# Adaptation sums as rows, the last post norm, three layer norms and the router by token halves, and the affine step folded into the next block's scale

### What does this kernel compute?

```python
c_act = silu(c)
mod = c_act @ mod_w[i] + mod_b[i]          # 6144 numbers a layer: shift, scale, gate, twice
x = x + (1 + g_f) * rms_norm(y, norm_ffn_post[i])
...
u  = h  * (1 + sc1) + sh1                  # second block: latent, and context with its own c_ctx
uc = hc * (1 + mc[1]) + mc[0]
h = layer_norm(alpha * h + g1 * mixer(u), ln_g[l, 0], ln_b[l, 0])
h = layer_norm(alpha * h + g2 * channel_mix(h * (1 + sc2) + sh2), ln_g[l, 1], ln_b[l, 1])
```

### Which lines change?

- **Blocks in DIRECT** (0 to 3, 8, 24 to 27) aren't multiplied by DVE. PE takes the D chunk in the ring as the streaming side: per part k four products, each with 128 of the 512 columns, into one of four groups of 32 PSUM partitions. The weights are 32 columns of `mod_cols`, zero but for silu(c) in one of them, so that block d lands in one row of the group; the context's column stands 16 further, and both come out at once.
- **The other 39 blocks** keep DVE's multiplication; PE's sum over partitions now has `mod_acc` as the streaming side and 32 weight columns with ones in one.
- `mod_read` adds the bank into `mod_rows`; when a layer is complete, `mod_turn` (PE) turns the rows into columns, once, and `mod_turned` (DVE) adds the bias. Layer 0 is turned twice.
- `ident` and `ones` move from the constants to the vectors. ACT's queue carries vectors and x alone, each with its own semaphore; the constants go on SP's queue behind the first seven chunks. The first norm's scale is made behind the norm.
- **Last post norm** by halves: `last_norm_by_half`. H for the latent tokens and HCX for the context's replace HC, and the KV products of the latent tokens are made apart from the context's.
- **Layer norms 0 to 2** by halves: `layer_norm_by_half`. mixout, down2 and hyout end with `split_end`, the FFN and Hyena's first four products begin with `split_begin`. H is made from the normalised X by one ACT step whose scale is ln_g(1 + sc) and whose shift is ln_b(1 + sc) + sh; the affine step on X (`affine`) comes behind it on ACT, for layer norm 2 only behind the first expert's gather.
- **Hyena's filters** come behind Hyena's first four products, in two groups, and the stream's tiles move with them.
- **Router:** logits, tokens and top two by halves; the first half's stand between the steps of the second half's norm.

```diff
+DIRECT = {0, 1, 2, 3, 8, 24, 25, 26, 27}
+MOD_ENDS = [3, 11, 23, 35, 47]
...
             def mod_sum():
...
-                eng.wait_ge(s.sem(f"used{c % RING}"), c // RING + 1)
-                n = 8 if 24 <= d < 28 else 4
...
-                for q in range(n):
-                    acc = mod_acc[:, d % 2, :] if q < 4 else R[:, 512 * (d % 2):512 * (d % 2) + 512]
-                    mm(b[:, q:q + 1], acc[:, (q % 4) * P:(q % 4 + 1) * P], ones[:, 0:1],
-                       signal="product_ready" if q == n - 1 else None)
+                row = 11 - d % 12
+                if d in DIRECT:
+                    eng.wait_ge(s.sem(f"landed{c % RING}"), 16 * (c // RING + 1))
+                    w = ring[:, c % RING, :]
+                    for k in range(KT):
+                        for q in range(4):
+                            at = k * 512 + q * P
+                            mm(b[32 * q:32 * q + 32, 0:P], one_row((0 if d < 24 else KT) + k, row), w[:, at:at + P],
+                               k == 0, k == KT - 1, "product_ready" if k == KT - 1 and q == 3 else None)
+                    read.append(c)
+                else:
+                    eng.wait_ge(s.sem(f"used{c % RING}"), c // RING + 1)
+                    for q in range(4):
+                        mm(b[32 * q:32 * q + 32, 0:P], one_row(2 * KT, row), mod_acc[:, d % 2, q * P:(q + 1) * P],
+                           signal="product_ready" if q == 3 else None)
+
+            def mod_turn(i):
+
+                b = bank("modturn", i)
+                eng.wait_ge(*drained("mod", MOD_ENDS[i]))
+                turn(b[:, 0:P], mod_rows[:, MOD_ENDS[i] // 12 % 2, :], signal="product_ready")
...
-            eng.wait_ge(s.sem("consts_loaded"), 48)
-            for _ in range(4):
-                mod_sum()
+            eng.wait_ge(s.sem("mod_cols"), 3)
+            mod_sum()
+            mod_sum()
             col_sums("ssq", 0, SQ, "sq_ready", 0)
+            mod_sum()
+            mod_sum()
+            mod_turn(0)
...
             feed_forward(1, 12, 24)
-            col_sums("ssq", 7, SQ, "sq_ready", 4)
+            split_end("down1", 2, HID, FT, {4: lambda: half_sum("ssq_first", 7, 0, 13)})
...
             for a in range(2):
                 b = bank("poolp", a)
                 for k in range(KT):
-                    eng.wait_ge(s.sem("h_ready"), 33 + k)
...
+                    if a == 0 and k == 4:
+                        half_sum("ssq", 7, 1, 14)
+                    sem, base = ("h_ready", 33) if a else ("h_first", 25)
+                    eng.wait_ge(s.sem(sem), base + k)
...
-            for j in range(4):
-                pair("mixout", j, MIXM)
-            col_sums("mean", 0, X, "z_ready", 0)
-            col_sums("ssq", 8, SQ, "sq_ready", 8)
+            split_end("mixout", 0, MIXM, KT, mean_sums(0, 0, 15))
             feed_forward(2, 4, 48)
+            split_end("down2", 2, HID, FT, mean_sums(1, 0, 19))
+            split_begin([("hx1", 0), ("hv", 0), ("hx0", 0), ("hx1", 1)], H, ("h_first", 41), ("h_ready", 57), mean_sums(1, 1, 21))
...
+            split_end("hyout", 0, WF, KT, mean_sums(2, 0, 23))
...
+            logits(0)
+            half_sum("mean", 2, 1, 25)
+            tokens(0)
+            half_sum("ssq", 10, 1, 26)
+            logits(1)
+            tokens(1)
...
         @block.scalar
...
-            eng.dma_start(vecs[:, :], vecs_d).then_inc(s.sem("consts_loaded"), 16)
-            eng.dma_start(consts[:, :], consts_d).then_inc(s.sem("consts_loaded"), 16)
-            eng.dma_start(X, x_d).then_inc(s.sem("consts_loaded"), 16)
-            eng.wait_ge(s.sem("consts_loaded"), 48)
+            eng.dma_start(vecs[:, :], vecs_d).then_inc(s.sem("vecs_loaded"), 16)
+            eng.dma_start(X, x_d).then_inc(s.sem("x_loaded"), 16)
+            eng.wait_ge(s.sem("vecs_loaded"), 16)
...
+            def affine(n):
+
+                eng.wait_ge(s.sem("h_ready"), own.counts["h_ready"])
+                for k in range(KT):
+                    f(X[:, k, :], X[:, k, :], ACT.Identity, scale=vec("ln_g", 8 * n + k),
+                      bias=vec("ln_b", 8 * n + k)).then_inc(own.up("x2_ready"), 1)
...
+            def layer_norm_by_half(n, name, whole, layer, half_at, spare=None):
+
+                eng.wait_ge(own.sem, own.value)
+                eng.wait_ge(s.sem("h_ready"), 40 if n == 0 else 48 + 8 * n)
+                shift, scale = modv[:, layer, half_at:half_at + 8], modv[:, layer, half_at + 8:half_at + 16]
+                stt(scale_a, scale, 1.0, vec("ln_g", 8 * n, 8), ALU.add, ALU.mult).then_inc(own.up("dve_step"), 1)
+                stt(shift_c, scale, 1.0, vec("ln_b", 8 * n, 8), ALU.add, ALU.mult).then_inc(own.up("dve_step"), 1)
+                eng.wait_ge(own.sem, own.value)
+                tt(shift_c, shift_c, shift, ALU.add).then_inc(own.up("coef"), 1)
+                groups = (8 - 2 * whole) // 4
+                for half in range(2):
+                    h = slice(half * P, (half + 1) * P)
+                    eng.wait_ge(*drained(name, whole + half * groups + groups - 1))
+                    for g in range(2):
+                        xs = X[:, 4 * g:4 * g + 4, h]
+                        stt(xs, xs, ALPHA, Y[:, 4 * g:4 * g + 4, h]).then_inc(own.up("dve_step"), 1)
...
+                    product = ("mean" if half else "mean_first"), n
+                    eng.wait_ge(product_ready, made(*product))
...
+                    if half and spare is not None:
+                        spare()
+                    sum_squares(h, 2)
+                    eng.wait_ge(*drained("ssq" if half else "ssq_first", 8 + n))
...
+            layer_norm_by_half(2, "hyout", 0, 3, 24, lambda: top_two(0))
+            top_two(1)
```

More of the change, by code:

```diff
@@ new lines, in out_whole @@
+            def out_whole(n, name, j):
+                eng.wait_ge(product_ready, made(name, j))
+                b = bank_of(name, j)
+                f(SQ[:, 2 * j:2 * j + 2, :], halves(b), ACT.Square).then_inc(own.up("squared"), 1)
+                if j == 0:
+                    eng.wait_ge(s.sem("shift_made"), n // 2 + 1)
+                for i in range(2):
+                    k = 2 * j + i
+                    ins = f(Y[:, k, :], b[:, i * T:(i + 1) * T], ACT.Copy, scale=shift_c[:, k:k + 1])
+                ins.then_inc(own.frees(name, j), 1)
@@ L1804, in _ @@
             gathered(1)
+            affine(2)
             for i in range(LOOP_AT):
@@ L1886, in pre_norm @@
                     eng.wait_ge(s.sem("h_ready"), 8 * n)
-                stt(scale_a, modv[:, layer, 24 * half + 8:24 * half + 16], 1.0, gain, ALU.add, ALU.mult).then_inc(own.up("dve_step"), 1)
-                eng.wait_ge(own.sem, own.value)
                 eng.wait_ge(*drained("ssq", 2 * n))
```

487 lines of the change are left out of this document (269 added, 218 removed).

### Where does the old version spend its time?

One profiled execution on the slowest core, in us unless ns is written; L12 is line 12 of the kernel. 1 busy time (PEld: TensorE's weight loads), 2 busy tenths in 40 slices (PEclk: granted clock), 3 DMA queues, 4 the chain that ended last, 5 costly groups with the idle time before them and its releaser, 6 DMA issues.

```text
span 2594.3 us, 34598 instructions
## 1 busy us (share of the span) xinstructions
PE 2389.4 (92%) x15084; PEld 1757.9 (68%) x15084; DVE 798.5 (31%) x1630; ACT 386.5 (15%) x871; POOL 0.2 (0%) x4
## 2 busy tenths in 40 slices
PE   2989999999999998998999998799988999979997
PEld 2877699889899885467888774765544445545554
DVE  5574526632956531233210333310000000000012
ACT  1121621002021002242000210200000000000002
POOL 0000000000000000000000000000000000000000
PEclk9989999999899999999999998799999999999999
DMA  9545037763657763114634300099999988999994
GB/s 405 216 192 208 2 130 265 290 256 129 262 226 292 285 266 124 71 66 154 245 145 162 114 1 0 12 427 427 424 427 428 391 302 347 427 427 426 424 386 190
DMA packets 44926, 646.57 MB, mean 249 GB/s; under 512 B 4976, under 2 KB 4976, under 8 KB 5104
## 3 DMA queue, kind: packets, MB, share of 16 engines
q1 hardware_dynamic: 43776, 636.51, 61.1%
q10 hardware_dynamic: 1008, 7.93, 0.8%
HBM read 643.37 MB, written 1.05 MB: 248 GB/s over the span
## 4 chain that ended last, share of the span: by engine, by line
PE 81%; DMA 11%; DVE 5%; ACT 2%; issue 1%; ACTq 0%; SPq 0%; DVEq 0%
PE psum L771 56%; PE psum L1064 23%; DMA ring<-in_stream 10%; DVE arena L1821 2%; ACT arena L1431 1%; DVE mod_acc L1827 1%; DMA arena<-in_x_t 1%; PE psum L775 1%; DVE TMP L2130 1%; PE psum L1019 0%; DVE TMP L1821 0%; DVE rstd L2059 0%; DVE arena L1827 0%; ACT TMP L1431 0%; DVE R L1821 0%
## 5 line engine op out<-in xcount | busy, mean ns | idle before, releaser
L771 PE MATMUL psum<-arena,ring 128*128 128x256 f32 (+2 forms) x6144 | 1178.7, 356 | 18.6 <-ACT arena L1431 16.4
L771 PEld LDWEIGHTS psum<-arena,ring 128*128 128x128 f32 (+1 forms) x6144 | 1033.5, 192 | 150.2 <-issue 33.0
L1064 PE MATMUL psum<-ring,arena 128*64 128x256 f32 (+4 forms) x6496 | 755.9, 389 | 50.8 <-DMA ring<-in_stream 41.9
L1064 PEld LDWEIGHTS psum<-ring,arena 128*64 128x64 f32 (+2 forms) x6496 | 399.9, 130 | 386.6 <-issue 226.0
L1827 DVE SCALAR_TENSOR_TENSOR mod_acc<-ring,small,mod_acc 128x512 f32<-128x512 f32 x336 | 252.6, 752 | 11.9
L1821 DVE TENSOR_TENSOR TMP<-TMP,psum 128x256 f32<-128x256 f32 (+2 forms) x56 | 27.3, 488 | 661.5 <-ACT TMP L1431 661.5
L1431 ACT ACTIVATE arena<-psum 128x512 f32<-128x512 f32 (+5 forms) x204 | 97.0, 491 | 500.6 <-PE psum L771 319.4
L1431 ACT ACTIVATE TMP<-psum 128x256 f32<-128x256 f32 (+3 forms) x74 | 35.1, 476 | 872.8 <-PE psum L1064 670.8
L771 PE MATMUL psum<-consts_sb,mod_acc 128*128 128x1 f32 x384 | 51.0, 255 | 63.5 <-DVE mod_acc L1827 57.9
L771 PEld LDWEIGHTS psum<-consts_sb,mod_acc 128*128 128x128 f32 x384 | 53.9, 209 | 66.7 <-issue 52.2
L1821 DVE TENSOR_TENSOR arena<-TMP,psum 128x512 f32<-128x512 f32 x37 | 25.4, 687 | 196.4 <-PE psum L771 193.4
(11 more groups left out here) (169 smaller groups left out, 1018.8 us busy)
## 6 DMA issues: line engine op xcount, KB each, us to landing
ring<-in_stream SPq DMA_DIRECT2D x303, 2048.0 KB, 12.9
arena<-in_tables ACTq DMA_DIRECT2D x2, 1024.0 KB, 4.8
R<-in_tables ACTq DMA_DIRECT2D x1, 1536.0 KB, 6.3
consts_sb<-in_consts ACTq DMA_DIRECT2D x1, 1310.0 KB, 17.5
arena<-in_x_t ACTq DMA_DIRECT2D x1, 1024.0 KB, 24.4
arena<-in_ctx_t ACTq DMA_DIRECT2D x1, 1024.0 KB, 4.8
out_t<-arena SPq DMA_DIRECT2D x1, 1024.0 KB, 3.9
vecs_sb<-in_vecs ACTq DMA_DIRECT2D x1, 802.5 KB, 9.9
```

Source lines behind the costliest of these rows:

```text
L771: ins = eng.matmul(out, lhsT, rhs, start=start, stop=stop)
L1064: ins = eng.matmul(out, lhsT, rhs, start=start, stop=stop)
```

### What were the times without the change?

| | |
|---|---|
| median of three runs | 2597.1 us (2594.35 to 2598.57) |
| the profiled execution | 2596.1 us |
| its span | 2594.3 us |
| PE busy | 2389.4 us, 92% |
| DVE busy | 798.5 us, 31% |
| ACT busy | 386.5 us, 15% |
| mean granted clock of PE | 0.973 |
| moved by DMA | 646.6 MB |
| expert stage | from about 1690 to 2570 us |

### What did the forecast say?

The prediction gave TensorE 81% of the chain of waits and DMA 11%, and sought time ahead of the expert stage. Eight terms sum to 108.9 us: 2487.2 for the profiled execution, 2488.2 as median; 2466 to 2525 holds 8 in 10.

### What happened to the run time?

New time over old: 0.9544, so faster.

| | before | after |
|---|---|---|
| median of four runs | 2597.2 us (2594.35 to 2598.57) | 2477.3 us (2476.95 to 2478.73) |
| the profiled execution | 2596.1 us | 2478.7 us |
| mean granted clock of PE | 0.973 | 0.986 |
| PE busy | 2389.4 us | 2344.7 us |
| DVE busy | 798.5 us | 743.8 us |

The ratio is 0.9544, with a 95% interval of 0.9533 to 0.9555: 4.6% faster. The forecast was 2488.2, so 10.9 us of the gain were not foreseen. In the profiled executions 117.4 us were gained against a sum of 108.9.

What follows compares the result with a forecast made beforehand.

Steps and rivals of the forecast that it cites:

- start: Kernel start up to "xr": PE multiplies the first four adaptation blocks from the ring, beginning "xr" at 34.6, not 61.62; 27.0 us saved.
- from there to the rotation: From "xr" to 223.82: direct ninth sum removes a 12.83 us wait and slow stretch, seven sums get cheaper; 17.3 us saved.
- the other sums: Thirty further short adaptation sums at 0.31 us gained each, less five turns at 0.2 us each; 8.3 us saved.
- blocks 24 to 27: Stretch from 666.18 to 727.67, where DVE makes each block twice and PE waits: 61.5 us becomes 51.8, 9.7 saved.
- last post norm: Between down1 and the pool product: sum, wait and norm by halves, idle and extra work 4.5 instead of 17.6; 13.1 us saved.
- first layer norm: From 1150.87 on, behind mixout: split by halves, second half covered by FFN products; 32.8 against 46.6, 13.8 us saved.
- second layer norm: From 1431.76 to 1454.56: norm by halves with Hyena's filters as cover; 12.8 us after, 11.0 us saved.
- third layer norm and router: From 1619.31 to the places: by halves, nothing long covering the second half; 57.4 us becomes 48.7, 8.7 saved.
- I take 0.5 us a sum: Price on PE of a short adaptation sum in four column strips, now 0.81 us; ends 0.24 and 1.1 us.
- 28.2 + 4.3 + 2.1: Time to "xr": block 3 landed at 28.2, last direct sum 4.3 at low clock, six short steps 2.1; "xr" at 34.6.
- if that cover were gone, 4.0 us: First layer norm: the affine step on ACT lies beside PE's FFN work, off the path; uncovered it would cost 4.0 us.
- No wait for mod_acc is left: Sign in PE's timeline: PE no longer waits for DVE's adaptation sums, where it waited 12.83 and 5.46 us.

### Why was the prediction right?

By its terms, from the profiled executions:

| term | forecast us | measured us |
|---|---|---|
| start | 27.0 | 27.5 |
| from there to the rotation | 17.3 | 17.7 |
| the other sums | 8.3 | 11.2, with all that isn't listed |
| blocks 24 to 27 | 9.7 | 11.5 |
| last post norm | 13.1 | 13.6 |
| first layer norm | 13.8 | 14.5 |
| second layer norm | 11.0 | 12.6 |
| third layer norm and router | 8.7 | 9.2 |
| sum | 108.9 | 117.8 |

- **The mechanism** held at every place, and no rival came in. Every term was a little too small, by 0.4 to 2.9 us, and no single step accounts for the 8.9.
- **"I take 0.5 us a sum"** was close. The step "near 0.5" that was to show it is 0.35, but the whole cost, from sum to sum, is 0.46; and the old sum costs 0.80, not 0.81. The forecast gain of 0.31 us a sum is 0.34: 1.2 us over 39 sums. The 0.5 was a choice between far ends, so that it fits is partly luck. The row of the attention, near 0.1 us a switch, is borne out by the 0.24 for two. The Trainium skill ("TensorEngine Tiling (Array Packing)", Key Properties) has a change of mode drain the engine; two changes cost 0.24 us here.
- **Direct sums** were taken at 2.15 us and step 1.89 alone and 1.82 in a pair: 1.6 us for the five behind the start. Waits for sums of a layer norm were taken at 0.4 and are 0.26 or none.
- **The other sums**: 30 of them give 10.2 us and the four turns behind the start take 0.8. The attention and the spectral products, below, make -0.5. The 2.3 us that are left lie in pieces of less than 1 us that no run takes apart.
- **The start** came out right by errors that cancel, which is luck. For 28.2 + 4.3 + 2.1 the trace has 29.16 + 1.95 + 3.03: block 3 came 1.0 us later, the last direct sum found the clock high (1.95 us, not 4.3), and the six short steps took 0.9 more. The constants behind seven chunks are worth 7.8 us by the run with them ahead, where the bytes left out of the sum say 2.8.
- **The affine step**: "if that cover were gone, 4.0 us", said of the first layer norm, is 5.7 there by the run with it on the path, and some 13 us in all three.
- **"No wait for mod_acc is left"**: one is, 1.29 us at 105.51. The prediction looked for DVE's next lateness behind its recurrence; it is ahead of it, at block 7.
- **Stages left alone** differ as well: from the context's products to the end of the attention it is 2.4 us more, and in the spectral products 1.9 less. Both fit a clock that differs between two executions, as the fourteen of the attention show; for the spectral products it is argued only.

### What carries over to other kernels?

Splitting a norm by halves is worth what is put between the halves, and every small step that stays on the second engine's queue counts there, even when the product that it feeds is not waiting. The price of a small group of instructions is read from one such group to the next, with the same work between, and not from its own step: here the steps said a gain of 0.46 us, the distances 0.34. And a stretch with DMA at 0.96 and PE at 0.94 is not bound by either: read it item by item before giving one of them a head start.

### What did the runs show of the hardware?

- Going from 128-column weights to four 32-column strips and back cost PE 0.24 us (14.37 us from sum to sum, less 13.91 for the 64 records between and 0.22 for the stream); eight more records in strips cost 0.22 us.
- One-column products with 128 weight columns are dear: eight records cost 0.80 us by themselves and 0.78 ahead of a short sum.
- Behind one and the same wait of 3.4 us eight records took from 1.96 to 3.75 us in fourteen executions; behind 1.25 to 1.51 us of idle, ahead of "xr", 256 records took 55.70 to 58.48 us in eleven. With fillers they took 55.85, twice, and 55.85 also in the kernel before, behind 3.60 us of idle.
- Beside a full queue of 2.1 MB chunks, the other queue moved 1.21 MB in 9.1 us, not quite a third of the total rate.
- ACT's 128-column steps took 0.40 us from memory to memory (3.18 for eight) and 0.27 from PSUM (2.13 for eight).
